# Where the second layer's modulation rows are made: all of them inside the differential attention

## The chip, the cores and the metric

One Trainium2 chip, one NeuronCore of it. The metric is the device time of one execution in microseconds (us), the median of the runs shown. The engines are named as in the profile: PE (matmul), PEld (its weight loads), DVE (VectorE), ACT (ScalarE), POOL (GpSimd), SP (SyncE, which here only issues DMAs).

## The reference

Two blocks in a row, each of two layers, on 256 tokens of width 1024, all in fp32. In the first block layer 0 is an mLSTM and neighbourhood attention mixer, layer 1 is differential attention; both layers go on with an attention over 256 memory tokens and a SwiGLU FFN of width 2816. The second block (convolutions, window and global attention, 16 experts) is modulated: of a vector `c` and a vector `c_ctx` it takes

```
sc  = silu(c);  scc = silu(c_ctx)
for i in range(2):                       # layers of the second block
    mods  = sc  @ ada_w[i] + ada_b[i]    # 1024 x 6144, split into six rows of 1024
    cmods = scc @ ada_w[i] + ada_b[i]
```

These `mods` depend on nothing that the first block computes, so the kernel can make them at any time ahead of the second block. The differential attention of the first block (8 heads, 256 queries, two maps per head) is

```
s = q . k * scale                        # per head two maps, 256 x 256 each
p = softmax(s);  a = p[0] - lam * p[1]
o = rms_norm(a @ v, subln_g) * (1 - lam_init)
out = o @ odd_w_out
```

## The kernel before

The program is one list of instructions per engine, written by hand, with semaphores between them; no scheduler reorders anything. Each engine takes its list strictly in order.

**Weights.** Everything that PE multiplies by comes from HBM in units of 1 MB (128 partitions x 4 x 512 fp32). `weight_plan` (L105) is the list of these units in the order in which SP loads them; SP issues load number u (L1089) as soon as unit u - 6 has been read by PE, because the first block has six raw slots (`RAW_SLOTS`, `slot_of`). SP also takes its list in order. A unit of a projection is split: ACT copies it, rounded, to one of four other slots (`split_through`, L1215), POOL subtracts this part from the unit in four pieces (L1130), and PE multiplies with three passes (L480 to L482). A unit of `ada_w`, the weights of the modulation, is not split: it is multiplied as it lies in its raw slot.

**Modulation rows.** For each layer there are three groups g of four columns blocks, each in two halves h: `ada_rows(l, g, h)` (L697 on, its matmul is L708) waits for four units, does 16 matmuls of 32 x 512, four of them side by side in the columns of the array, and sets all four units' slots free at its end. After h = 1 ACT copies the bank to `mods_rows` (`evac`, L1237), PE transposes it (`ada_T`, L721) and DVE adds the bias (`ada_T`, L1646). So a layer takes 24 units, 6 calls of `ada_rows` and 3 of `ada_T`. Before, layer 1 makes group 0 around the memory attention (one call ahead of it, one behind it) and groups 1 and 2 in the FFN, one call behind each of the first four gate and up blocks.

**Differential attention.** PE's loop has one step per head: scores of head i + 2 (L746), transposes of head i's weights (`turn`, L593, waits for DVE), sum of squares of head i - 2 (L753), values of head i - 1 (L604). ACT does the exponentials of head i (L1396), copies the values (L1406, L1409) and the transposed weights (L1237). DVE does the maxima of head i + 2 (L1923), the normalisation of head i (L1931 to L1937) and the root sums (L1951, L1953). Behind the last head come a square root, eight scalings (L1958), eight copies of ACT (L1423) and eight subtractions (L1962), and then `out_proj(("odd_out",))`. The four units of `odd_w_out` are loaded and split while the odd input projection ends.

## Time and profile before

| | us |
|---|---|
| median of 3 runs | 2703.64 (2700.6 to 2710.88) |
| profiled execution, its own time | 2697.06 |
| its span, first to last instruction | 2695.3 |
| first block, layer 1: differential attention, first score to first matmul of its output projection | 677.04 to 744.12 |
| memory attention, end of the query projection to first matmul of its output projection | 846.0 to 883.1 |
| gate and up blocks of the FFN, first matmul to first matmul of down | 918.33 to 1070.46 |

Over the whole span PE is busy 81%, DVE 28%, ACT 23%, POOL 27%. The profiled execution is 6.6 us under the median, so a sum made in its rows is carried over to the median as a difference. A row of the trace's timeline gives the start in us, the duration in us, engine, line and operation, and in brackets how long the engine was idle before and what ended that.

### The profile page before, as it was taken

Reading aid. Unit: us, or ns where it says so; the run is one execution under the profiler, and the core shown is the slowest. Engines: PE = TensorE matmul, PEld = TensorE weight load, DVE = VectorE, ACT = ScalarE, POOL = GpSimd, SP = SyncE. Lnnn points to the kernel's source line nnn. Section 1 sums busy time; section 2 is a strip of 40 time slices with the busy share of each in tenths; the row PEclk is TensorE's granted clock in tenths of the full one; section 3 lists DMA queues with packets and bytes.
Section 4 is the critical chain, followed back from the end, with each engine's and each line's share of the span. In section 5 each row is a group of like instructions: output and inputs, shape, how many; then the busy total and the mean of one; then the engine's idle time right before and its main releaser. Section 6 shows DMA issues by size and latency. Waiting matters only on the chain.

```text
span 2695.3 us, 30975 instructions
## 1 busy us (share of the span) xinstructions
PE 2194.5 (81%) x12020; PEld 1401.7 (52%) x12020; DVE 763.4 (28%) x1433; ACT 627.5 (23%) x896; POOL 732.2 (27%) x610
## 2 busy tenths in 40 slices
PE   7969889989597899899897999999969865555545
PEld 6838678878386788644544443344347531111111
DVE  4661221122722211255544021121165430000001
ACT  3524233433533234211421000000021310000000
POOL 6618257787163477700201000000001000000000
PEclk9979889989799899999797999999989878888887
DMA  7415468644045587522100999999953039999996
GB/s 253 134 37 188 152 223 304 223 156 164 32 156 172 188 293 246 201 104 78 47 32 32 369 409 410 410 410 410 408 189 125 22 153 409 409 409 410 409 409 252
DMA packets 220671, 635.90 MB, mean 236 GB/s; under 512 B 10040, under 2 KB 16440, under 8 KB 220424
## 3 DMA queue, kind: packets, MB, share of 16 engines
q1 hardware_dynamic: 217520, 623.79, 61.2%
q0 software_dynamic: 2880, 10.29, 1.5%
q8 instruction: 81, 1.33, 0.2%
q14 instruction: 38, 0.31, 0.0%
q10 hardware_dynamic: 152, 0.17, 0.0%
HBM read 633.17 MB, written 1.05 MB: 235 GB/s over the span
## 4 chain that ended last, share of the span: by engine, by line
PE 59%; DMA 19%; DVE 9%; SPq 4%; issue 3%; ACT 3%; POOL 2%; DVEq 0%; ACTq 0%
PE bank L974 11%; PE bank L480 8%; PE bank L482 8%; PE bank L481 8%; DMA ring<-in_w_gate 8%; PE bank L846 5%; DMA ring<-in_w_down 5%; SPq L1061 4%; PE bank L550 3%; DMA ring<-in_w_up 3%; PE bank L986 2%; POOL ring_r L1130 2%; PE bank L997 2%; PE bank L604 2%; DMA ring<-in_ffn_w_gu 2%
## 5 line engine op out<-in xcount | busy, mean ns | idle before, releaser
L1130 POOL TENSOR_TENSOR ring_r<-ring,ring_r 128x512 fp32r<-128x512 f32 (+1 forms) x544 | 668.0, 1277 | 388.3 <-ACT ring_r L1215 347.8
L974 PE MATMUL bank<-ring,arena 128*64 128x512 f32 (+1 forms) x3072 | 570.1, 679 | 236.5 <-DMA ring<-in_w_gate 81.8
L480 PE MATMUL bank<-ring_r 128*128 128x256 f32 (+1 forms) x1504 | 467.4, 311 | 53.5 <-DVEq L1633 27.2
L974 PEld LDWEIGHTS bank<-ring,arena 128*64 128x64 f32 (+1 forms) x3072 | 171.8, 137 | 617.2 <-issue 604.8
L1215 ACT ACTIVATE ring_r<-ring 128x2048 fp32r<-128x2048 f32 (+1 forms) x138 | 253.7, 1841 | 461.9 <-PE bank L482 227.1
L482 PE MATMUL bank<-xT_r,ring_r 128*128 128x256 f32 x1248 | 358.2, 287 | 0.0
L481 PE MATMUL bank<-ring_r 128*128 128x256 f32 x1248 | 356.8, 286 | 0.0
L480 PEld LDWEIGHTS bank<-ring_r 128*128 128x128 f32 x1504 | 293.2, 195 | 81.1 <-DVEq L1633 29.8
L482 PEld LDWEIGHTS bank<-xT_r,ring_r 128*128 128x128 f32 x1248 | 243.8, 195 | 0.0
L481 PEld LDWEIGHTS bank<-ring_r 128*128 128x128 f32 x1248 | 242.3, 194 | 0.9 <-issue 0.7
L1160 POOL TENSOR_TENSOR arena<-const 128x1024 f32<-128x1024 f32 x6 | 12.5, 2081 | 789.1 <-DVEq L1633 723.3
L2199 DVE TENSOR_TENSOR xT<-xT,bank 128x512 f32<-128x512 f32 x80 | 55.0, 687 | 529.8 <-PE bank L997 529.8
L1237 ACT ACTIVATE arena<-bank 128x512 f32<-128x512 f32 (+1 forms) x150 | 87.3, 582 | 269.5 <-PE bank L482 76.3
L846 PE MATMUL bank<-xT,ring 128*128 128x512 f32 (+1 forms) x384 | 132.7, 504 | 3.6 <-DVEq L1633 2.0
L846 PEld LDWEIGHTS bank<-xT,ring 128*128 128x128 f32 x384 | 72.6, 190 | 60.2 <-issue 51.9
L482 PE MATMUL bank<-ring_r 128*128 128x512 f32 x256 | 102.5, 400 | 0.0
L604 PE MATMUL bank<-arena 128*64 128x256 f32 (+1 forms) x304 | 91.6, 445 | 12.7 <-DVEq L1636 10.7
L593 PE MATMUL bank<-const,arena 128*128 128x128 f32 x272 | 49.7, 325 | 49.2 <-DVE arena L1738 29.0
L1613 ACT ACTIVATE arena<-bank 128x512 f32<-128x512 f32 x24 | 13.1, 595 | 325.5 <-PE bank L1016 325.5
L2211 DVE TENSOR_TENSOR arena<-bank,arena 128x512 f32<-128x512 f32 x24 | 15.5, 686 | 248.7 <-PE bank L974 248.7
L986 PEld LDWEIGHTS bank<-arena 128*128 128x128 f32 x640 | 76.3, 200 | 12.0 <-issue 12.0
L581 PE MATMUL bank<-arena 64*128 64x256 f32 (+1 forms) x256 | 77.1, 475 | 6.6 <-DVEq L1636 4.7
(270 smaller groups left out, 2477.4 us busy)
## 6 DMA issues: line engine op xcount, KB each, us to landing
ring<-in_w_gate SPq DMA_DIRECT2D x128, 1024.0 KB, 18.2
ring<-in_w_up SPq DMA_DIRECT2D x128, 1024.0 KB, 18.4
ring<-in_w_down SPq DMA_DIRECT2D x128, 1024.0 KB, 18.4
ring<-in_ada_w SPq DMA_DIRECT2D x48, 1024.0 KB, 6.4
ring<-in_ffn_w_gu SPq DMA_DIRECT2D x40, 1024.0 KB, 5.5
ring<-in_ffn_w_down SPq DMA_DIRECT2D x20, 1024.0 KB, 5.1
ring<-in_mem_wkv SPq DMA_DIRECT2D x16, 1024.0 KB, 5.1
ring<-in_w_in SPq DMA_DIRECT2D x16, 1024.0 KB, 14.2
```

The lines of the kernel that those rows point to most:

```text
L480: pe.matmul(dst, w_hi, v_hi, start=first, stop=False)
L481: pe.matmul(dst, w_lo, v_hi, start=False, stop=False)
L482: return pe.matmul(dst, w_hi, v_lo, start=False, stop=last)
L550: mm = pe.matmul(b[:, :], src(c, t), wb(c), start=(c == 0), stop=(c == KC - 1))
L604: mm = pe.matmul(b[p0:p0 + dv, 256 * i:256 * i + 256], u["v"][kb][:, i * dv:(i + 1) * dv], probsT_of(u)[:, kb, :], start=(kb == 0), stop=( ...
L846: mm = pe.matmul(b[:, 0:n], wb(c)[:, at:at + P], xT[:, c, 0:n], start=(c == 0), stop=(c == KC - 1))
L974: mm = pe.matmul(dst[nb][W * j:W * j + W, :], src[:, 2 * q + c, W * j:W * j + W], wide_of((u0 + k) % RING)[:, c, UN * nb:UN * nb + UN], st ...
L986: mm = pe.matmul(bank[6 + h][:, P * c:P * c + P], xhat[:, t, P * (4 * h + c):P * (4 * h + c) + P], moe_pick[:, t, :], start=(n == 0), stop ...
L1061: sp.dma_start(wide_of((v + k) % RING), view[:, 2 * q:2 * q + 2, :]).then_inc(ring_in[(v + k) % RING], 16)
L1130: pool.tensor_tensor(lo[:, c], whole[:, c], hi_of(u)[:, c, 0:n], ALU.subtract).then_inc(*signal("w_lo", (u, c)))
L1215: act.activation(hi_of(u)[:, 0:kc, 0:n_col], ring[:, slot, 0:kc, 0:n_col], ACT.Copy).then_inc(*signal("w_hi", u))
L1237: link(act.activation(dst, src, func))
```

## The change

The 24 units of layer 1's modulation move in `weight_plan` to the place between the units of `odd_w_in` and of `odd_w_out`. `ada_rows(1, ...)` is called in the first six steps of the differential attention, between the scores of head i + 2 and the transposes of head i; `ada_T(1, g)` in steps 2, 4 and 6. They use PE's banks 0 and 1, and the sums of squares, which alternated between these two, use bank 1 alone. ACT copies the three groups at the ends of steps 1, 3 and 5. The splits of `odd_w_out`, which ACT made ahead of the attention, are held back and made one at the end of each of the steps 6 to 9. From memory attention and FFN of layer 1 all of it is taken out; layer 0 stays.

```diff
@@ weight_plan
             matrix(("odd_in",), w["odd_w_in"][0])
+            for g in range(3):
+                for h in range(2):
+                    ada_half(1, g, h)
             matrix(("odd_out",), w["odd_w_out"][0])
...
-        for h in range(2):
+        for h in range(2 if layer == 0 else 0):
             ada_half(layer, 0, h)
...
-            if b // UN < 4:
+            if b // UN < 4 and layer == 0:
@@ PE
-                    b = open_bank(key, 5 + g) if g else dense_bank(key)
+                    b = open_bank(key, 0) if l else open_bank(key, 5 + g) if g else dense_bank(key)
...
-                b = open_bank(("modsT", l, g), 4)
+                b = open_bank(("modsT", l, g), 1 if l else 4)
...
-                        b = open_bank(("ss", u["n"]), u["n"] % 2)
+                        b = open_bank(("ss", u["n"]), 1)
...
                             diff_scores(diff_units[i + 2])
+                        if i in (2, 4, 6):
+                            ada_T(1, i // 2 - 1)
+                        if i < 6:
+                            ada_rows(1, i // 2, i % 2)
                         if i < C_HEADS:
                             turn(diff_units[i])
@@ ACT
+                    hold[0] = place[unit_at[("odd_out", 0, 0)]]
...
                             evac_T(diff_units[i - 1])
+                        if i in (1, 3, 5):
+                            g = i // 2
+                            act.wait_ge(*full(("modsT",) + ((0, 2), (0, 1), (1, 0))[g]))
+                            evac(("ada", 1, g), mods_rows[g % 2])
+                            done("mods_rows", (1, g))
+                        if 5 < i < C_HEADS + 2:
+                            hold[0] += 1
+                            split_through(hold[0])
+                    hold[0] = len(split_units)
@@ DVE
                             diff_maxima(diff_units[i + 2])
+                        if i in (2, 4, 6):
+                            ada_T(1, i // 2 - 1)
```

On SP, the loads of layer 1 from the odd input projection to the end of gate and up stand in this order before:

```order
L1089 DMA ring<-in_odd_w_in 128x4x512 x12
L1089 DMA ring<-in_odd_w_out 128x4x512 x4
L1089 DMA ring<-in_mem_wkv 128x4x512 x8
L1089 DMA ring<-in_mem_wq 128x4x512 x4
L1089 DMA ring<-in_ada_w 128x4x512 x8
L1089 DMA ring<-in_mem_wo 128x4x512 x4
L1089 DMA ring<-in_ffn_w_gu 128x4x512 x4
L1089 DMA ring<-in_ada_w 128x4x512 x4
L1089 DMA ring<-in_ffn_w_gu 128x4x512 x4
```

And so now, down to the last gate and up unit of full width:

```order
L1098 DMA ring<-in_odd_w_in 128x4x512 x12
L1098 DMA ring<-in_ada_w 128x4x512 x24
L1098 DMA ring<-in_odd_w_out 128x4x512 x4
L1098 DMA ring<-in_mem_wkv 128x4x512 x8
L1098 DMA ring<-in_mem_wq 128x4x512 x4
L1098 DMA ring<-in_mem_wo 128x4x512 x4
L1098 DMA ring<-in_ffn_w_gu 128x4x512 x20
```

The 24 loads stand together, between the loads of `odd_w_in` and of `odd_w_out`, and none is left between the loads of memory attention and FFN.

On PE, the end of step 1 and step 2 of the differential attention before (L593 turns head i, L604 are values, L746 scores, L753 the sum of squares; in brackets what the instruction waits for):

```order
L593 MATMUL bank6<-const,arena 128x128 [waits bank_free6,probs]
L593 MATMUL bank6<-const,arena 128x128 x3
L604 MATMUL bank7<-arena 128x256 [waits bank_free7,probsT]
L604 MATMUL bank7<-arena 128x256
L746 MATMUL bank4<-arena 128x256 [waits bank_free4]
L746 MATMUL bank4<-arena 128x256
L746 MATMUL bank5<-arena 128x256 [waits bank_free5]
L746 MATMUL bank5<-arena 128x256
L593 MATMUL bank6<-const,arena 128x128 [waits bank_free6,probs]
L593 MATMUL bank6<-const,arena 128x128 x3
L753 MATMUL bank0<-arena,const 128x256 [waits bank_free0,ssq]
```

The same place now, from the scores of step 2 on (L749 scores, L724 the transposes of the modulation rows, L711 the matmuls of `ada_rows`, L596 turn, L756 sum of squares, L607 values):

```order
L749 MATMUL bank4<-arena 128x256 [waits bank_free4]
L749 MATMUL bank4<-arena 128x256
L749 MATMUL bank5<-arena 128x256 [waits bank_free5]
L749 MATMUL bank5<-arena 128x256
L724 MATMUL bank1<-const 128x128 [waits bank_free1,mods_rows]
L724 MATMUL bank1<-const 128x128 x3
L711 MATMUL bank0<-ring,const 32x512 [waits raw_in2,raw_in1,raw_in3,raw_in0,bank_free0]
L711 MATMUL bank0<-ring,const 32x512 x15
L596 MATMUL bank6<-const,arena 128x128 [waits bank_free6,probs]
L596 MATMUL bank6<-const,arena 128x128 x3
L756 MATMUL bank1<-arena,const 128x256 [waits bank_free1,ssq]
L607 MATMUL bank7<-arena 128x256 [waits bank_free7,probsT]
```

The matmuls of `ada_rows`, with a wait for four loads at their head, now stand ahead of the transposes of head i, and everything of that head on PE is queued behind them.

On ACT, the end of step 5, step 6 and the head of step 7 now (L1406 exponentials, L1416 and L1419 copies of values, L1246 copies of transposed weights and of modulation rows, L1224 a split):

```order
L1246 ACTIVATE arena<-bank 128x512 [waits act_step,bank_full6,bank_full7]
L1246 ACTIVATE const<-bank 128x512 [waits act_step,bank_full0,bank_full1]
L1406 ACTIVATE arena,small<-bank,small 128x256 [waits act_step,nmax]
L1406 ACTIVATE arena,small<-bank,small 128x256 [waits act_step] x3
L1416 ACTIVATE x<-bank 128x256 [waits act_step,bank_full7]
L1419 ACTIVATE arena<-bank 128x256 [waits bank_full1]
L1246 ACTIVATE arena<-bank 128x512 [waits act_step,bank_full6,bank_full7]
L1224 ACTIVATE ring_r<-ring 128x2048 [waits act_step,raw_in4,half_read]
L1406 ACTIVATE arena,small<-bank,small 128x256 [waits nmax]
```

The copy of the modulation rows (`const<-bank`) stands ahead of the exponentials of head 6, and the first split of `odd_w_out` ahead of those of head 7; before, neither stood in this loop.

## Rows read from the trace of the kernel before

**Rows 1.** The profile's page: the span, and the chain by engine.
```profile
span 2695.3 us, 30975 instructions
PE 59%; DMA 19%; DVE 9%; SPq 4%; issue 3%; ACT 3%; POOL 2%; DVEq 0%; ACTq 0%
```
**Rows 2.** Busy time by stretch, differential attention: window, length, engines, PEclk, DMA, GB/s.
```profile
706.00:712.00 6.00, 5.69 (x18) 3.80 (x18) 5.12 (x11) 1.92 (x7) 0.00 (x0) 0.51 0.00 0
712.00:718.00 6.00, 1.96 (x10) 1.45 (x10) 5.50 (x12) 4.65 (x15) 0.00 (x0) 1.00 0.00 1
sum 67.10, PE 36.70 PEld 24.94 DVE 53.13 ACT 36.34 POOL 8.18; mean PE 4.08 PEld 2.77 DVE 5.90 ACT 4.04 POOL 0.91
```
**Rows 3.** Timeline of PE in the differential attention, and its output projection's start.
```profile
681.67 3.35 PE L746 MATMUL bank<-arena 64*128 64x256 f32 x8 [2.56 <-ACTq L1399]
712.44 0.66 PE L593 MATMUL bank<-const,arena 128*128 128x128 f32 x4 [0.74 <-DVE arena L1937]
744.12 0.79 PE L480 MATMUL bank<-ring_r 128*128 128x512 f32 x1 [10.47 <-DVE x_r L1962]
```
**Rows 4.** Busy time of L708 alone, one call: window, length, PE, PEld, PEclk, DMA, GB/s.
```profile
846.00:849.70 3.70, 3.64 (x32) 0.94 (x32) 1.00 0.65 200
```
**Rows 5.** Timeline of PE in gate and up, and what PE waited for there.
```profile
918.33 0.58 PE L480 MATMUL bank<-ring_r 128*128 128x256 f32 x1 [2.57 <-DVEq L1633]
943.33 3.64 PE L708 MATMUL bank<-ring,const 128*32 128x512 f32 x32
946.90 0.66 PE L721 MATMUL bank<-const 128*128 128x128 f32 x4
1019.05 0.35 PE L480 MATMUL bank<-ring_r 128*128 128x256 f32 x1 [1.36 <-issue]
1070.46 0.48 PE L480 MATMUL bank<-ring_r,arena_r 128*128 128x512 f32 x1
PE bank L480 <- POOL ring_r L1130: 4.4, 8, 0.6
```
**Rows 6.** Timeline of ACT, PE and DVE around the memory attention.
```profile
846.14 0.60 ACT L1237 ACTIVATE arena<-bank 128x512 f32<-128x512 f32 x1 [2.28 <-PE bank L482]
849.60 1.13 PE L581 MATMUL bank<-arena 128*128 128x256 f32 x4
861.79 1.91 ACT L1215 ACTIVATE ring_r<-ring 128x2048 fp32r<-128x2048 f32 x1 [1.88 <-DMA ring<-in_mem_wo]
864.36 1.91 ACT L1215 ACTIVATE ring_r<-ring 128x2048 fp32r<-128x2048 f32 x1 [0.66 <-DMA ring<-in_mem_wo]
880.85 0.42 DVE L1753 TENSOR_TENSOR x_r<-bank,ring_r 128x256 fp32r<-128x256 f32 x1
883.06 0.50 PE L480 MATMUL bank<-ring_r 128*128 128x512 f32 x1
```
**Rows 7.** Timeline of SP and ACT: four loads issued together, the splits at their landing.
```profile
883.19 0.37 SPq L1089 DMA_DIRECT2D ring<-in_mem_wo  x1
888.52 1.92 ACT L1215 ACTIVATE ring_r<-ring 128x2048 fp32r<-128x2048 f32 x1 [16.50 <-DMA ring<-in_mem_wo]
891.20 1.92 ACT L1215 ACTIVATE ring_r<-ring 128x2048 fp32r<-128x2048 f32 x1 [0.77 <-DMA ring<-in_mem_wo]
897.99 1.92 ACT L1215 ACTIVATE ring_r<-ring 128x2048 fp32r<-128x2048 f32 x1 [0.79 <-DMA ring<-in_ffn_w_gu]
```
**Rows 8.** Timeline of DVE and POOL: the same operations beside POOL's work and without it.
```profile
860.56 0.62 DVE L1738 TENSOR_SCALAR arena<-arena,small 128x256 f32<-128x256 f32 x2
867.67 2.47 DVE L1738 TENSOR_SCALAR arena<-arena,small 128x256 f32<-128x256 f32 x2
133.58 10.09 POOL L1130 TENSOR_TENSOR ring_r<-ring,ring_r 128x512 fp32r<-128x512 f32 x8 [11.36 <-ACT ring_r L1215]
136.27 1.37 DVE L1753 TENSOR_TENSOR x_r<-x,ring_r 128x256 fp32r<-128x256 f32 x1
151.40 0.42 DVE L1753 TENSOR_TENSOR x_r<-x,ring_r 128x256 fp32r<-128x256 f32 x1
```

More of the change, by code:

```diff
@@ L780, in _ @@
                     pe.wait_ge(*after("sc_silu", 0))
-                ada_rows(layer, 0, 0)
+                    ada_rows(layer, 0, 0)
                 pe.wait_ge(*after("proj", ("mem_q", layer, 1, "out", 1)))
                 attend(mem_units(layer))
-                ada_rows(layer, 0, 1)
+                if layer == 0:
+                    ada_rows(layer, 0, 1)
                 pe.wait_ge(*after("oT", (f"mem{layer}", X_HEADS - 1)))
@@ L792, in _ @@
                     project_T(("up", layer, b), x_parts, width)
-                    if b < 4:
+                    if layer == 0 and b < 4:
                         ada_rows(layer, 1 + b // 2, b % 2)
-                    if b in (0, 2):
+                    if layer == 0 and b in (0, 2):
                         ada_T(layer, b // 2)
-                ada_T(layer, 2)
+                if layer == 0:
+                    ada_T(layer, 2)
                 def hidden_ready(c):
@@ L1446, in _ @@
                 hold[0] = len(split_units)
-                if layer:
-                    act.wait_ge(*full(("modsT", 0, 2)))
                 follow(("mem_q", layer, 1))
-                evac(("ada", layer, 0), mods_rows[0])
-                done("mods_rows", (layer, 0))
+                if layer == 0:
+                    evac(("ada", layer, 0), mods_rows[0])
+                    done("mods_rows", (layer, 0))
                 roots(n0 + 1, ("mem_o", layer, 0), ("mem_o", layer, 1))
@@ L1472, in _ @@
                             act.activation(hi, product, ACT.Copy).then_inc(*signal("h_hi", (layer, i)))
-                        if b in (1, 3):
+                        if layer == 0 and b in (1, 3):
                             g = 1 + b // 2
@@ L1476, in _ @@
                                 act.wait_ge(*full(("modsT", layer, 0)))
-                            elif layer:
-                                act.wait_ge(*full(("modsT", 0, 1)))
                             evac(("ada", layer, g), mods_rows[g % 2])
@@ L1982, in _ @@
                             done("hid", (layer, i))
-                        if k // 2 in (0, 2):
+                        if layer == 0 and k // 2 in (0, 2):
                             ada_T(layer, k // 4)
-                ada_T(layer, 2)
+                if layer == 0:
+                    ada_T(layer, 2)
                 residual_norm(n0 + 2, ("down", layer))
```

## The prediction, made before the changed kernel ran

> **What bounds the kernel now.** I read the page first: the chain that ended last lies 59% on PE and 19% on DMA [rows 1]. That is an average, so I then took the three stretches that the change touches, each by its own windows and timeline.
>
> In the differential attention PE is not the bound. Of 67.10 us PE is busy 36.70 and DVE, the busiest, 53.13 [rows 2]; the heads go at some 6 us each by the chain ACT, DVE, PE, and no DMA moves anything (0.00 of the DMA in the windows shown). The reader is to see two things there: PE has 30.4 us to spare, and its granted clock goes up and down, 0.51 in one stretch and 1.00 in the next [rows 2]. Head 5 is turned at 712.44, and the output projection starts at 744.12, after 10.47 us in which PE waits for DVE [rows 3].
>
> In gate and up, from 918.33 to 1070.46, PE is the bound: it waits in all 4.4 us for POOL's splits and once 1.36 us [rows 5]. One call of `ada_rows` there holds PE for 3.64 us at clock 1.00 [rows 4, 5]. The memory attention has such a call in front and one behind, and in its middle ACT stands still for loads of `mem_wo` that wait behind the modulation's units [rows 6].
>
> **What is taken away.** *FFN:* four calls at 3.64 are 14.6 us of a PE that is the bound; three transposes of 0.66, about half of each beside other matmuls, 1.1; the 4.4 of waiting for POOL and the 1.36 should go too, because they come from weights that land late behind the modulation's loads [rows 5]. Sum 21.5; if those waits are POOL's own pace, 15.7. POOL, ACT and SP then have nothing but the FFN's own units to serve, and I see nothing new that ends last.
>
> *Memory attention:* the last copy of the queries ends at 846.74 and the scores start at 849.60, behind the call: 2.7 us. ACT's two splits in the middle wait 1.88 and 0.66 for loads that will have landed long before: 2.5. DVE's last piece ends at 881.27 and the output projection starts at 883.06: 1.7 [rows 6]. Sum 7.0, between 4 (if DVE's slow stretch beside POOL takes back the middle part) and 7. The other half of `mem_wo` is split late as well, after ACT waited 16.50 for it [rows 7]; what PE loses by that is not in a row, between 0 and 2, and I take 1.
>
> So 29.5 us go, with 20 and 32 as ends.
>
> **What is added.** In the differential attention 24 units have to pass through six raw slots, four at a time. Four slots are loaded ahead, two more land in the first step. From there each step has the same form: at the end of a call four slots come free, SP issues four loads, and the next call needs the first two of them (the other two of its four came with the batch before). [rows 7] show such a batch: four loads from 883.19 on, behind a call that ended then; the first is split at 888.52, the second at 891.20, the fourth at 897.99. So a call starts 8.1 us after the one before ended. PE's slack does not help: everything of head i on PE is queued behind the call, and ACT's exponentials of heads 2, 4 and 6 behind the copy of modulation rows that follows a call.
>
> How long a call takes depends on the clock. It was 3.64 at clock 1.00 [rows 4]; at the lower level, which is 1.2 GHz instead of 2.4, it would be 7.3. No row shows a call after a long wait. Between calls PE now has some 3.5 us of work and the rest idle; in this attention the clock has fallen in stretches of that kind, and come back after a busy one [rows 2]. I take the middle, 5.5, and keep 3.64 and 7.3 as ends. The Trainium skill (TensorE: Matmul & The Clock Gate, section "HAM oscillation — how this bites in real kernels") describes a loop of short runs of matmuls with waits for DMA between them, in which each wait gives the clock back and each run begins at the low level. That rule speaks against this change, and the trace agrees as far as the 0.51 of [rows 2] goes; by it no call but the first has its 3.64.
>
> The first call comes behind the scores of head 2, which ended at 685.02 [rows 3]. The 8.18 us of POOL in this stretch [rows 2] were splits of `odd_w_out` at its start, beside which DVE is slower, and ACT had one more split there; both move away. I take 1.5 us for that (between 0 and 3): the call runs from 683.5 to 687.2, with the clock still up. Five more steps of 8.1 + 5.5 = 13.6 end the last call at 755.2. Head 5 is turned then instead of at 712.44: 42.8 us late.
>
> Behind it the loop has its old length and three extras: ACT's copy of modulation rows ahead of the exponentials of head 6, a split of 1.9 ahead of those of head 7, and a normalisation of head 7 beside POOL, where the two `tensor_scalar` took 2.47 instead of 0.62 [rows 8]. ACT and DVE wait in that loop anyway, so I count 2.5 of their 4.5. Then the four splits reach POOL so late that its last 5 us run beside the eight scalings, which read two tensors of SBUF; such an operation took 1.37 beside POOL and 0.42 without it [rows 8]. About 3.4 us of overlap cost 2.4. Sum of the tail 4.9, between 1 and 8.
>
> The attention is 47.7 us longer; with a call at 3.64 and a short tail 34, with calls of 7.3 and a long tail 63.
>
> **Sum.** 47.7 - 29.5 = 18.2 us more. Against the profiled execution, 2697.06, that is 2715.3. This execution lay 6.6 under the median of the runs, so the forecast for the median is 2703.64 + 18.2, about 2722.
>
> What PE computes is the same as before; what the change gives back is PE's time where PE is the bound, and what it pays is DMA latency where no transfer ran before.
>
> **Rivals.**
>
> *The refill goes at full clock and without a gap (no change).* If the activity of the calls keeps the clock up, a step is 8.1 + 3.64 = 11.7, the last call ends at 745.9, and with 2.5 of tail the cost is 36, the net +6.5. If loads also follow each other at the 2.7 us of [rows 7], 10.8 a step, the last call ends at 741, the cost is 31.5, the net +2. I put this rival at 2708. For it: PE's work between two calls may keep the idle time short. Against: the fallen clock in the same loop. By the fit in the Trainium skill (DMA: Bandwidth & Descriptors, section "Anatomy of one DMA — SWDGE (gpsimd) path"), 2.0 us and then the bytes at 436 GB/s, which is made for another issuing engine, 1 MB lands after 4.4 us and the next 2.4 later, 6.8 instead of 8.1; this estimate from that page would take 6.5 us off the five steps and leave about +12. The rows have 8.1, and they decide.
>
> *PE's slack hides it (faster).* The place is the wait for loads at the head of each call. If the four units were always there, six calls of 3.64, 21.8 in all, would fit into PE's 30.4 idle us, the heads would grow by perhaps 4 and the tail by 4.9, and the net would be 9 - 29.5 = -20.5, that is 2683. It decides from the point where four units arrive in a head's 6 us. For it speaks the idle PE, and that no other DMA runs; against it that four loads need 14.8 us from the issue to the split of the fourth [rows 7], and that only six slots exist.
>
> *Worse than forecast.* The clock stays low through all calls (a step of 15.4, 767.8 for the last, cost 60 with the tail), and in gate and up only PE's own 15.7 us come back, 4 to 7 in the memory attention: net +36, 2740.
>
> **How the numbers follow.** A measurement of this kernel can tell about 0.5%, 13.5 us, from no change. Forecast (2722, own range 2712 to 2731) 0.55; full clock 0.28; hidden 0.07; worse 0.10. Faster by over 0.5% is the hidden case and a rest, 0.08. Within 0.5% are nearly all of the full clock case and the quarter of the forecast that lies under 2717: 0.38. Slower 0.54. The range for 8 in 10 runs from 2703, which takes in most of the full clock case, to 2738.
>
> **What would show it.** Right: in the changed profile the calls of `ada_rows` in the attention start some 13 us apart from the second on, each with an idle time in front that a load of `ada_w` ends; SP's issues of `ada_w` come in fours behind each call; the granted clock is under 1.00 between the calls; the attention takes about 115 us instead of 67; gate and up take about 131 instead of 152, with no wait for POOL at the heads of blocks; scores of the memory attention follow the queries at once. Wrong: calls that follow the heads at 6 us (the slots do not bind); calls of 3.64 throughout (the clock term is 9 us too large); a FFN that gains only 15 us, with POOL as the releaser; or a stretch elsewhere that moves at all, since layer 0 and the second block should only shift.

## The result and the profile after

The changed kernel takes 2724.84 us (median of 5 runs, 2722.24 to 2728.20) against 2703.08 for the kernel before, run beside it. The medians lie 21.8 us apart; the ratio of the two on record is 1.0068, with a 95% interval of [1.0052, 1.0085], which is 14 to 23 us. The prediction was 2722 us, with 0.54 on slower by over 0.5%.

The profiled execution took 2722.24 us. The page, to be held against [rows 1]: the span is 25.1 us longer, and the shares of the chain have hardly moved, so the page alone does not say where the time went.

```profile
span 2720.4 us, 30976 instructions
PE 59%; DMA 19%; DVE 10%; SPq 4%; issue 3%; ACT 3%; POOL 2%; DVEq 0%; ACTq 0%; POOLq 0%
```

Stage by stage it does (us, each stage from its first matmul to that of the next; lines have moved by some ten, L708 is now L711):

| stage | before | after | change | forecast |
|---|---|---|---|---|
| all up to the differential attention | 677.0 | 683.6 | +6.5 | 0 |
| differential attention | 67.1 | 118.2 | +51.2 | +47.7 |
| its output projection to the end of the queries | 102.0 | 101.7 | -0.3 | 0 |
| memory attention | 37.0 | 30.4 | -6.6 | -7.0 |
| `mem_o` projection and norm | 35.3 | 35.4 | +0.1 | -1.0 |
| gate and up | 152.1 | 125.2 | -27.0 | -21.5 |
| the rest | 1624.8 | 1626.0 | +1.1 | 0 |

In the first line PE does the same work on both sides. In the thirteen profiles taken of the changed kernel and its variants the attention starts between 679.5 and 685.2, most of them near 683, and at 684.3 in e1 below, whose code up to there is that of the kernel before. So the profiled execution of the kernel before was a quick one in its first part, and the 25.1 us of the two spans hold 6.5 that are not the change's. The three stretches that the change touches sum to +17.7 with the `mem_o` line, where 18.2 was forecast.

The differential attention of the changed kernel, cut at the beginnings and ends of its calls. The columns are the stretch, its length, then busy time and instructions of PE, PEld, DVE, ACT and POOL, the granted clock, the DMA share and GB/s:

```profile
core 0: us, PE busy (x) PEld busy (x) DVE busy (x) ACT busy (x) POOL busy (x), PEclk, DMA share, GB/s
683.57:690.78 7.21, 5.02 (x25) 3.29 (x25) 4.78 (x12) 3.84 (x14) 0.00 (x0) 0.89 0.52 187
690.78:696.98 6.20, 6.20 (x34) 1.42 (x34) 3.60 (x10) 0.67 (x4) 0.00 (x0) 0.58 0.01 3
696.98:705.04 8.06, 1.66 (x13) 1.08 (x13) 1.55 (x3) 0.60 (x1) 0.00 (x0) 0.86 0.87 306
705.04:710.94 5.90, 5.89 (x33) 1.52 (x34) 0.00 (x0) 0.00 (x0) 0.00 (x0) 0.61 0.80 293
710.94:719.08 8.14, 4.29 (x21) 2.78 (x21) 3.56 (x10) 6.41 (x20) 0.00 (x0) 1.00 0.87 307
719.08:724.42 5.34, 5.34 (x33) 1.63 (x34) 0.00 (x0) 0.00 (x0) 0.00 (x0) 0.68 0.87 319
683.57:801.80 118.23, 69.82 (x348) 32.97 (x348) 55.20 (x107) 43.90 (x105) 20.06 (x16) 0.74 0.63 225
```

From the second row on every second row is a call, and the row behind it the time until the next call. Between the end of a call and the start of the next lie 8.06, 8.14, 8.03, 7.97 and 8.08 us; the calls take 6.20, 5.90, 5.34, 5.85, 5.33 and 5.89 where the same call took 3.64 at clock 1.00 [rows 4]. While a call runs, the granted clock is 0.58 to 0.68, and DVE and ACT have nothing to do from the second call on. The length of a call times its granted clock is 3.6 us in all three, the 3.64 of full clock again. The clock does not fall in the same place in all of them; the third call in three parts:

```profile
719.08:719.90 0.82, 0.82 (x8) 0.31 (x12) 0.00 (x0) 0.00 (x0) 0.00 (x0) 0.99 1.05 390
719.90:723.00 3.10, 3.10 (x20) 1.09 (x16) 0.00 (x0) 0.00 (x0) 0.00 (x0) 0.50 1.05 386
723.00:724.42 1.42, 1.42 (x13) 0.23 (x6) 0.00 (x0) 0.00 (x0) 0.00 (x0) 0.89 0.37 133
```

This call, which PE reached after 2.98 us without work, begins at the high level of 2.4 GHz, falls to the low one of 1.2 and rises at its end; the fifth (after 2.80 us) does the same. The second, fourth and sixth, after 5.1 to 6.4 us, begin at 0.50, and so does the first, which has no idle time just ahead of it. PE's busy time has grown by 33.1 [rows 2], and all of DVE's is still 55 of 118 us.

What ended PE's idle time in this stretch (us in all, times, longest):

```profile
PE bank L711 <- DMA ring<-in_ada_w: 22.4, 5, 6.4
PE bank L483 <- DVE x_r L1980: 13.1, 1, 13.1
```

Five of six calls wait for a load. The loads are issued in fours behind each call. The first two of such a batch (issued at 697.05 and 697.46, shortest, median and longest time from issue to landing):

```profile
DMA to landing us min/median/max: 5.1/6.3/7.4
```

The second landed at 704.9 and the call started at 705.04. This is the forecast's mechanism: PE cannot start before the second load of a batch that was issued when the call before ended.

Gate and up, before and after, at some stretches (columns as above; the first fence is the kernel before, the second the changed one):

```profile
918.33:930.00 11.67, 11.67 (x79) 11.67 (x80) 0.00 (x0) 0.00 (x0) 11.67 (x11) 0.78 0.20 60
975.50:988.00 12.50, 11.25 (x90) 10.60 (x89) 1.54 (x3) 7.21 (x6) 11.82 (x11) 1.00 1.02 362
1050.00:1070.40 20.40, 20.40 (x177) 20.40 (x176) 2.80 (x5) 9.55 (x9) 19.07 (x23) 1.00 0.69 242
```

```profile
969.28:981.00 11.72, 11.71 (x87) 11.72 (x88) 0.00 (x0) 3.80 (x3) 11.72 (x11) 0.86 0.27 86
1020.00:1050.00 30.00, 30.00 (x259) 30.00 (x258) 2.84 (x5) 12.65 (x11) 27.12 (x23) 1.00 0.57 184
```

After the change PE runs through gate and up without a wait, 259 matmuls in 30 us. Before, the 12.5 us behind a call held 90; at the pace of the third row (177 in 20.4) they would have held 108. One of the waits of the kernel before, between two matmuls that follow each other (timeline of PE):

```profile
949.16 0.28 PE L482 MATMUL bank<-xT_r,ring_r 128*128 128x256 f32 x1
950.06 0.39 PE L480 MATMUL bank<-ring_r 128*128 128x256 f32 x1 [0.62 <-POOL ring_r L1130]
```

### The profile page after: what moved, and what is told of

Read it like the earlier page. It is cut to its first block, busy times and chain, and to the rows that moved or that the text cites. A ratio compares the mean times of both kernels' runs of the same rounds, so it can differ in the third digit from the quotient of the medians.

```text
span 2720.4 us, 30976 instructions
## 1 busy us (share of the span) xinstructions
PE 2205.2 (81%) x12020; PEld 1405.3 (52%) x12020; DVE 763.7 (28%) x1433; ACT 628.1 (23%) x896; POOL 730.7 (27%) x610
## 4 chain that ended last, share of the span: by engine, by line
PE 59%; DMA 19%; DVE 10%; SPq 4%; issue 3%; ACT 3%; POOL 2%; DVEq 0%; ACTq 0%; POOLq 0%
PE bank L983 11%; DMA ring<-in_w_gate 8%; PE bank L483 8%; PE bank L485 8%; PE bank L484 8%; PE bank L855 5%; DMA ring<-in_w_down 4%; SPq L1070 4%; PE bank L553 3%; DMA ring<-in_w_up 3%; PE bank L995 2%; PE bank L1006 2%; POOL ring_r L1139 2%; PE bank L607 2%; PE bank L711 2%
## 5 line engine op out<-in xcount | busy, mean ns | idle before, releaser
L1224 ACT ACTIVATE ring_r<-ring 128x2048 fp32r<-128x2048 f32 (+1 forms) x138 | 253.5, 1841 | 409.7 <-PE bank L485 280.1
L1246 ACT ACTIVATE arena<-bank 128x512 f32<-128x512 f32 (+1 forms) x150 | 87.2, 582 | 292.8 <-PE bank L485 96.4
L607 PE MATMUL bank<-arena 128*64 128x256 f32 (+1 forms) x304 | 91.6, 445 | 13.2 <-DVEq L1652 11.3
L995 PE MATMUL bank<-arena 128*128 128x128 f32 x640 | 78.6, 286 | 3.8 <-DVE arena L2196 3.8
## 6 DMA issues: line engine op xcount, KB each, us to landing
ring<-in_w_gate SPq DMA_DIRECT2D x128, 1024.0 KB, 18.2
```

Of the source, the lines that this page charges most:

```text
L607: mm = pe.matmul(b[p0:p0 + dv, 256 * i:256 * i + 256], u["v"][kb][:, i * dv:(i + 1) * dv], probsT_of(u)[:, kb, :], start=(kb == 0), stop=( ...
L995: mm = pe.matmul(bank[6 + h][:, P * c:P * c + P], xhat[:, t, P * (4 * h + c):P * (4 * h + c) + P], moe_pick[:, t, :], start=(n == 0), stop ...
L1224: act.activation(hi_of(u)[:, 0:kc, 0:n_col], ring[:, slot, 0:kc, 0:n_col], ACT.Copy).then_inc(*signal("w_hi", u))
L1246: link(act.activation(dst, src, func))
```

## The experiments

All kernels were timed beside runs of the kernel before; the ratio is to those, with its 95% interval. "Waits" is PE's idle time that a load of `ada_w` ended in the differential attention, of one profiled execution.

| kernel | median us | ratio | attention | waits |
|---|---|---|---|---|
| before | 2703 to 2706 | 1 | 67.1 | none |
| after | 2724.84 | 1.0068 [1.0052, 1.0085] | 118.2 | 22.4 |
| e1 rows left out | 2674.42 | 0.9888 [0.9870, 0.9905] | 68.3 | none |
| e2 the same, splits held back | 2674.81 | 0.9898 [0.9878, 0.9918] | 67.9 | none |
| e3 six calls on resident units | 2692.27 | 0.9947 [0.9929, 0.9964] | 85.3 | none |
| e4 every second head, group 2 in the FFN | 2703.94 | 0.9993 [0.9982, 1.0005] | 82.2 | 2.8 |
| e5 e4 in halves | 2701.57 | 0.9989 [0.9978, 1.0000] | 84.5 | 8.7 |
| e6 six calls, every second head | 2690.51 | 0.9947 [0.9935, 0.9959] | 87.1 | 16.7 |
| e7 after, extra matmuls | 2725.46 | 1.0080 [1.0063, 1.0096] | 120.2 | 17.3 |
| e8 after, half the bytes | 2705.98 | 1.0003 [0.9993, 1.0013] | 100.0 | 9.7 |
| e9 after, ten slots | 2702.89 | 0.9993 [0.9983, 1.0003] | 97.5 | 7.6 |
| e10 e6, ten slots | 2684.31 | 0.9926 [0.9913, 0.9940] | 75.8 | none |
| e11 e10, whole calls | 2683.69 | 0.9922 [0.9909, 0.9936] | 79.4 | none |
| e12 e10, one split moved | 2679.96 | 0.9909 [0.9892, 0.9927] | 71.7 | none |

### e1 and e2: the gain by itself, and the place of the splits

```diff
@@ weight_plan
-            for g in range(3):
-                for h in range(2):
-                    ada_half(1, g, h)
             matrix(("odd_out",), w["odd_w_out"][0])
@@ PE, differential attention
-                        if i in (2, 4, 6):
-                            ada_T(1, i // 2 - 1)
-                        if i < 6:
-                            ada_rows(1, i // 2, i % 2)
@@ ACT (e1 only; e2 keeps these lines)
-                    hold[0] = place[unit_at[("odd_out", 0, 0)]]
...
-                        if 5 < i < C_HEADS + 2:
-                            hold[0] += 1
-                            split_through(hold[0])
```

> Layer 1's 24 units, its six calls and three transposes are left out altogether (the second layer takes the first layer's modulation), and odd_w_out is split where it was before the change. What is left is the gain alone. Theory 'gain': the differential attention is as before the change (67), the memory attention is 6.5 shorter, gate and up 27 shorter: 2703 - 33 = 2670. Rival 'only PE's own time comes back' (the waits for POOL in gate and up and the stalls in the memory attention are POOL's and DVE's own pace): 2703 - 15.7 - 4 = 2683.

> As e1, but the four splits of odd_w_out are held back to the ends of steps 6 to 9, as in the changed kernel. Theory 'tail': the splits beside head 7 and the eight scalings cost 2 to 5 us by themselves: 2673 to 2675, the scalings above 5 us instead of 3.2. Rival: they are hidden, since ACT and POOL have time there: equal to e1 within 1 us.

e1 leaves out layer 1's modulation rows, so its output is not that of the program; it stands for the time alone. It gives the gain as 31 us (2705.72 to 2674.42, interval 26 to 35), where 33 were expected. In its trace the memory attention takes 30.3 and gate and up 126.2, close to the 30.4 and 125.2 of the changed kernel, so the second theory, by which only PE's own time comes back, falls. Between e1 and the changed kernel lie 50.4 us of time and 49.9 us of differential attention: all that the change pays is there.

e2 cannot be told from e1 by its time: the two intervals overlap, and four runs of each do not settle 2 to 5 us. The traces say more. The eight scalings of its tail and those of e1 (timeline of DVE, start and duration):

```profile
740.26 6.36 DVE L1962 SCALAR_TENSOR_TENSOR x<-x,lam,arena 128x256 f32<-128x256 f32 x8 [2.11 <-ACT arena L1427]
```

```profile
746.65 3.26 DVE L1957 SCALAR_TENSOR_TENSOR x<-x,lam,arena 128x256 f32<-128x256 f32 x8 [2.04 <-ACT arena L1422]
```

The price of the late splits is there, 3.1 us, as the tail theory says, and yet the attention is as long as in e1 (67.9 and 68.3). What e2 pays at the end e1 pays earlier, above all at the start, where POOL's splits stand beside DVE's first heads: the first head is turned 7.5 us after the attention's start in e2 and 9.5 in e1. So these two profiles go with the rival: moving the splits costs nothing on balance.

### e3: no loads between the calls

```diff
@@ weight_plan
-            for g in range(3):
-                for h in range(2):
-                    ada_half(1, g, h)
+            ada_half(1, 0, 0)
@@ ada_rows
-                ws = [weights(key + (h, j)) for j in range(4)]
+                ws = [weights((key + (h, j)) if l == 0 else ("ada", 1, 0, 0, j)) for j in range(4)]
```

> All six calls stay where the change put them, but read the four units of the first call, so nothing is loaded between calls (the other 20 units are left out, the rows are wrong for them). Theory 'refill': without loads a step is as long as PE's work in it, 4.6 of a head + a call of 3.6 to 5.5, some 8 to 10 instead of 13.8; six steps 12 to 24 longer than before the change, tail 4: attention 83 to 95, in all 2703 - 33 + 16 to 28, about 2686 to 2698. Rival 'order on PE': the heads wait for the call and the copies of rows whatever the loads, a step stays near 13, about 2718. Rival 'PE's idle time takes the calls': steps of 6, attention 72, about 2676.

The attention falls from 118.2 to 85.3, the time to 2692. The first three calls (timeline of PE):

```profile
691.45 5.87 PE L709 MATMUL bank<-ring,const 128*32 128x512 f32 x32
698.91 3.64 PE L709 MATMUL bank<-ring,const 128*32 128x512 f32 x32
707.66 3.64 PE L709 MATMUL bank<-ring,const 128*32 128x512 f32 x32
```

Two things are to be seen: the calls come 6.5 to 8.8 us apart, 7.6 on the mean, instead of 13.8, and from the second on they take 3.64, all without a load to wait for. This is the theory of the refill. The rest, 17 us over e1, is what six calls cost PE and the chain of ACT, DVE and PE in six neighbouring heads even when their data is there.

### e4 and e5: a call in every second head

```diff
@@ PE, differential attention (e4)
-                        if i in (2, 4, 6):
-                            ada_T(1, i // 2 - 1)
-                        if i < 6:
-                            ada_rows(1, i // 2, i % 2)
+                        if i in (4, 8):
+                            ada_T(1, i // 4 - 1)
+                        if i in (0, 2, 4, 6):
+                            ada_rows(1, i // 4, i // 2 % 2)
@@ PE, differential attention (e5 against e4)
-                            ada_rows(1, i // 4, i // 2 % 2)
+                            ada_rows(1, i // 4, i // 2 % 2, range(2))
                         if i < C_HEADS:
                             turn(diff_units[i])
                         if i >= 2:
                             square_sums(diff_units[i - 2])
+                        if i in (0, 2, 4, 6):
+                            ada_rows(1, i // 4, i // 2 % 2, range(2, 4))
```

> Groups 0 and 1 are made in steps 0, 2, 4 and 6 of the differential attention (one call in every second head), group 2 stays in the FFN behind the third and fourth gate and up block as before the change. Theory 'refill': two heads take 12 us, a refill 8.1, so no call waits more than a us or two; the attention pays 4 calls of which half is hidden, 8 to 12, and 2 to 4 of tail; 6.6 of the memory attention and 13.5 of gate and up come back: 2693 to 2699, faster than both. Rival 'order on PE': each call costs its whole 5.5 to 6 and its wait, 28 with the tail, less 20: about 2711.

> As e4 (calls in steps 0, 2, 4, 6; group 2 in the FFN), but each call is cut in two: eight matmuls between the scores and the turn, eight behind the sum of squares. In e4 DVE waited some 2 us per call for the sum of squares, because the whole call of 3.64 stood ahead of a turn that PE could have done after 2.5 us. Theory 'place in the step': with 1.82 ahead of the turn nothing waits; the attention falls from 82.2 to 74 to 76, in all 2696 to 2698. Rival 'PE's time': four calls need their 14 to 21 us wherever they stand, 2703 again.

e4 cannot be told from the kernel before, and misses both its expectations. One call alone waits for a load, 2.8 us, as the refill theory had it. No single term made the miss; each was a little worse than taken. The attention is 15.1 longer than before, at the upper end of 10 to 16; the memory attention gives back 5.3 instead of 6.6 and gate and up (140.3) 11.9 instead of 13.5; and the kernel before ran at 2705.72 beside it, where 2703 was taken. The stages sum to -2.1 us. The two calls left in gate and up cost 14.1 there, against e1.

In e5 the halves stand where PE was idle, but the attention does not shorten (84.5). The second half of e5's first call and the first half of its second (timeline of PE):

```profile
691.04 1.92 PE L711 MATMUL bank<-ring,const 128*32 128x512 f32 x16
701.50 3.64 PE L711 MATMUL bank<-ring,const 128*32 128x512 f32 x16 [4.94 <-DMA ring<-in_ada_w]
```

The slots are set free at the end of the second half, 692.97, and the next call starts 8.5 us behind it: a call that is drawn out holds its slots longer, and the refill that e4 had nearly hidden is back, 8.7 us of waits instead of 2.8. The theory of the place in the step did not come true. That the slots are the reason is an argument here; e10 and e11, with more slots, try it.

### e6: all six calls, in every second head

```diff
@@ PE, against e5
-                        if i in (0, 2, 4, 6):
+                        if i in (0, 2, 4, 6, 8):
...
+                    ada_rows(1, 2, 1)
                     pe.wait_ge(*after("y_lo", ("diff", C_HEADS - 1)))
                     out_proj(("odd_out",))
@@ ACT, behind the eight copies
+                    hold[0] = len(split_units)
+                    split_through(place[unit_at[("odd_out", 0, 1)]])
+                    act.wait_ge(*full(("modsT", 1, 0)))
+                    evac(("ada", 1, 2), mods_rows[0])
+                    done("mods_rows", (1, 2))
+                    split_through(place[unit_at[("odd_out", 1, 1)]])
```

> All six calls in the attention, but in every second step: halves as in e5 in steps 0, 2, 4, 6 and 8, the sixth behind the last sum of squares, where PE waits 13 us for DVE; the splits of odd_w_out behind ACT's last copies. Theory 'refill': no two calls are closer than 12 us except the last two, so the refill of 8.1 is hidden; attention 67 + 8 as in e5 + 3 to 6, since the first split of odd_w_out comes late; all of the gain of e1 (31): 2705 - 31 + 11 to 14 = 2685 to 2688, faster than both kernels. Rival 'the tail is the critical part': the sixth call waits its 8.1 and takes 5.9, and odd_w_out lands 10 behind it: 10 us more, 2696.

2690.51, a little above the expected 2685 to 2688, and 0.53% faster than before. Its attention, 87.1, is 6 above the 78 to 81 of the forecast. The waits of PE show why it is not less: all five later calls start 8.0 to 8.5 us after the end of the one before, and four of them wait visibly for a load. The rival's tail is there in part too: the sixth call ends at 767.8, and the output projection starts 2.6 us behind it, when ACT's second split of `odd_w_out` is done. (The profiled execution, 2696.45, is the slowest of the six.)

```profile
PE bank L711 <- DMA ring<-in_ada_w: 16.7, 4, 5.5
```

### e7: is a call slow because of the clock?

```diff
@@ ada_rows
+                if l and h == 0:
+                    for _ in range(4):
+                        pe.matmul(b[:, :], ident, kT[:, 0:2, :].rearrange("p a b -> p (a b)"), start=True, stop=True)
                 ws = [weights(key + (h, j)) for j in range(4)]
```

> The changed kernel with four extra 128 x 512 matmuls ahead of the first, third and fifth call (they fill PE's idle time before the wait for loads; the call then overwrites their bank, so the result stays). Theory 'clock': a call is slow because PE was idle ahead of it; the third and fifth fall from 5.34 to about 3.7, the second, fourth and sixth, without extra matmuls, stay at 5.9; 3 to 5 us less in the attention, 2720 to 2722. Rival 'loads': a call is slow because four loads land in the ring while it reads it; the third and fifth stay at 5.3 and the time at 2725 or above.

The second and third call, and the extra matmuls ahead of the third (L710), in the timeline of PE, and below them the same stretches by windows:

```profile
707.32 5.41 PE L714 MATMUL bank<-ring,const 128*32 128x512 f32 x32 [6.31 <-DMA ring<-in_ada_w]
717.74 5.29 PE L710 MATMUL bank<-arena,const 128*128 128x512 f32 x8
722.96 3.64 PE L714 MATMUL bank<-ring,const 128*32 128x512 f32 x32
```

```profile
717.74:722.96 5.22, 5.22 (x11) 1.91 (x9) 2.16 (x6) 2.29 (x9) 0.00 (x0) 0.67 1.05 391
722.96:726.60 3.64, 3.64 (x34) 1.01 (x34) 0.00 (x0) 0.00 (x0) 0.00 (x0) 1.00 0.66 241
```

The first, third and fifth call, behind extra matmuls, take 3.64 each; the others 5.41, 5.39 and 5.83. The call at 3.64 has the DMA at 241 GB/s beside it, so loads that land meanwhile do not make a call slow: that rival falls. The changed kernel had shown the other half: its first call took 6.20 with the DMA at 3 GB/s. The clock does it. But the time does not move: the extra matmuls run at 0.67 themselves and end at 722.96, some 2.2 us after the loads would have let the call go (the second one needed landed at 720.6), and the 1.7 won in the call are gone. I had expected 3 to 5 us less; here the low level is paid by the extra matmuls instead of by the call.

### e8: half the bytes

```diff
@@ ada_half
-            units.append((("ada", layer, g, h, j), ada[:, UK * h:UK * h + UK, UN * c:UN * c + UN]))
+            units.append((("ada", layer, g, h, j), ada[:, UK * h:UK * h + (2 if layer else UK), UN * c:UN * c + UN]))
```

> The changed kernel with loads of half the bytes for layer 1's units (each unit's first two of four rows of blocks; the calls multiply these twice, so the rows are wrong, and PE's work stays). Theory 'bytes': a landing is some 2.5 us plus 2.7 per MB; the second landing comes 5.2 instead of 7.9 after the issue, a step is 11.1 instead of 13.8, five steps 13 us shorter: about 2711. Rival 'fixed latency': the 5.2 to the first landing is not bytes; the second lands at 6.5, five steps 7 us shorter: about 2718.

The first two loads of a batch, from issue to landing, and PE's waits:

```profile
DMA to landing us min/median/max: 4.0/4.4/4.9
```

```profile
PE bank L711 <- DMA ring<-in_ada_w: 9.7, 5, 3.9
```

The first landing comes 4.0 us after the issue instead of 5.1, the second 4.9 after its own instead of 7.4. A call starts 5.5 to 5.6 us after the end of the one before instead of 8.1. That is the theory of the bytes, 12.5 us in five steps; the other 5.8 of the 18.3 by which the attention is shorter are calls that take less, 3.64 for two of them. PE waits less ahead of them on the whole, but the idle time just ahead of a call does not decide alone: the one behind 0.29 us took 4.94, the one behind 2.61 took 3.64. 2706 is below both expectations, because both left out that the calls could become shorter as well.

### e9 to e12: ten slots

```diff
@@ slots of the units (e9, and e10 to e12)
+                if not n_ada:
+                    last4 = [b for b in split_units if b < u][-HI_SLOTS:]
+                    ten = [RAW_AT + (p + i) % RAW_SLOTS for i in range(RAW_SLOTS)] + [HI_AT + place[b] % HI_SLOTS for b in last4]
...
+                slot = ten[n_ada % len(ten)]
@@ ACT, e10 against e6
-                    split_through(place[unit_at[("odd_out", 0, 1)]])
...
+                    hold[0] = len(split_units)
+                    split_through(place[unit_at[("odd_out", 0, 1)]])
                     act.wait_ge(*after("rms", "diff"))
@@ e12 against e10
-                    split_through(place[unit_at[("odd_out", 0, 1)]])
+                    split_through(place[unit_at[("odd_out", 0, 0)]])
                     act.wait_ge(*after("rms", "diff"))
```

> The changed kernel with ten slots for layer 1's units instead of six: the four slots of the rounded copies, idle in the attention, take units too. Calls and their places stay. Theory 'slots': loads then follow one another at the 2.7 us of the trace, four units 10.8; the last call ends 57 to 60 us after the attention's start instead of 82, the attention is 94 to 97 instead of 118, in all 2702 to 2705. Rival 'latency whatever the slots' (each call waits for loads issued at the end of the one before): step 13.8, 2725.

> As e6 (halves of calls in steps 0, 2, 4, 6, 8, the sixth behind the last sum of squares), with the ten slots of e9 and the first two splits of odd_w_out ahead of ACT's square root. Theory 'slots': in e6 four of six calls still waited 8.1 us after the one before, 16.7 us of waiting; with ten slots no call waits, the attention falls from 87 to 74 to 78, in all 2680 to 2684. Rival 'PE and DVE in the step': the heads grow by the calls' 11 to 20 us anyway, 2688 to 2691 as e6.

> As e10, but the five calls in the loop whole, between the scores and the turn, instead of in halves. Theory 'place in the step': a whole call of 3.64 stands ahead of a turn that could go after 2.5 us, DVE waits some 2 us for the sum of squares at each of five calls: 5 to 10 us above e10. Rival 'only the slots count' (in e5 the halves only held the slots longer): equal to e10 within 2 us.

> As e10, but only one split of odd_w_out stands ahead of ACT's square root, the second behind the eight copies. In e10 the two splits made the square root start at 746.2 though DVE had its sums at 744.4 and the eight scalings beside POOL took 6.34 us instead of 3.26. Theory 'tail': the square root is 1.5 to 2 us earlier, the scalings 2 us shorter; the attention falls from 75.8 to 71 to 73, in all 2680 to 2682. Rival 'hidden' (as e2 against e1, where the splits' place did nothing): 2684 as e10.

e9 is the changed kernel with nothing but more slots, and it takes back the whole loss: 2702.89, as expected. Its last call ends 61.2 us after the attention's start, a little over the 57 to 60 expected and against 82.0 in the changed kernel, and three calls wait instead of five; three of the six take 3.64 again:

```profile
PE bank L731 <- DMA ring<-in_ada_w: 7.6, 3, 4.2
```

With ten slots and calls in every second head (e10) no call waits; 2684.31 is at the upper end of what was expected. Against e6 it also has its first two splits in another place, so its 6 us are not the slots' alone; e9 is the run with nothing else changed. e11, with whole calls, has the same time, and its attention is 3.6 longer in its one profile, of its slowest run; 5 to 10 us were expected, so the halves do next to nothing.

e10 still held a loss in its tail. The eight scalings of e10, of e12, and the attention of e12 by windows:

```profile
749.41 6.34 DVE L2004 SCALAR_TENSOR_TENSOR x<-x,lam,arena 128x256 f32<-128x256 f32 x8 [5.10 <-ACT arena L1463]
```

```profile
746.58 4.62 DVE L2004 SCALAR_TENSOR_TENSOR x<-x,lam,arena 128x256 f32<-128x256 f32 x8 [2.80 <-ACT arena L1463]
682.23:753.94 71.71, 53.93 (x345) 25.31 (x345) 52.27 (x106) 39.63 (x103) 5.14 (x4) 0.92 0.96 352
```

With one split less ahead of the square root DVE waits 2.8 instead of 5.1, and the scalings take 4.62. The attention is 4.1 shorter and the time 2679.96, at the lower end of what was expected. The times alone do not part e12 from e10, as their intervals overlap; the traces, one of each, show where the 4 us lie. e12 is 0.91% faster than the kernel before, where the changed kernel was 0.68% slower. It carries six calls in 71.7 us, 3.4 more than e1 without any. The last row shows what this rests on: the DMA is busy 0.96 of the stretch, 0.63 in the changed kernel. The 24 units are moved in the same stretch as in the change that lost some 20 us.

## Why the prediction came out as it did, step by step

The time and the sign were forecast, 2722 against 2724.84, and what bounds the attention was forecast too. That the sum came so close is in part luck: the attention cost 3.5 us more than its term, gate and up gave back 5.5 more, the memory attention and `mem_wo` together 1.5 less, and these cancel to the half us between 17.7 and 18.2. Of the ends, the 32 of what is taken away is more than its terms give (21.5, 7 and 2 make 30.5).

- **A step of 8.1 + 5.5.** Measured: 8.06 and 5.66 on the mean of the last five, 13.7. The wait is what [rows 7] had shown at another place. Shown by e3 (no loads: 7.6 a step), e8 (half the bytes: 10.2) and e9 (more slots). The estimate from the page of the Trainium skill that the prediction named (DMA: Bandwidth & Descriptors), 6.8 us from the issue to the second landing, is not what these loads of SP do: they took 7.8 (0.4 to the second issue and 7.4 from there).
- **The clock.** The middle of 3.64 and 7.3 was a choice between two rows, and the calls took 5.3 to 6.2. e7 shows that it is the clock and not the loads. Where the clock would be low was partly wrong: a sign named was a clock under 1.00 between the calls; it was 0.86, 1.00, 0.86, 1.00 and 0.86 there, and the low level lies mostly in the calls themselves. The Trainium skill (TensorE: Matmul & The Clock Gate, section "HAM oscillation — how this bites in real kernels") has it that in a loop of short bursts with waits for DMA every burst begins at the low level. The trace agrees in four of the six calls; the third and fifth, behind waits of 2.98 and 2.80, begin at 0.99 and 1.00 and fall to 0.50 on the way, and cost 1.7 more than at full clock all the same. In e7 the calls that follow other matmuls have 1.00 throughout.
- **The first call at 3.64, with the clock still up.** Wrong: 6.20 at clock 0.58. PE had been busy for 5.02 of the 7.21 us ahead of it, at 0.89; why the clock fell there is not shown, only that with the extra matmuls ahead of it (e7) this call took 3.64. It started 7.2 us after the attention's start, where 6.5 was forecast. Together 3.3 us, nearly the whole of the 3.5 by which the attention was longer than forecast.
- **The tail of 4.9.** 36.2 from the end of the last call, 31.7 before, so 4.5. The scalings beside POOL took 5.87 instead of 3.25, the forecast's 2.4 and a little. e2 adds that the early splits cost 2.0 at the start, where the prediction booked 1.5, so this is in good part a term that moves rather than one that is added.
- **Gate and up, 21.5.** This is the step that failed: 27.0 came back. Calls and transposes held PE for 15.9, as forecast (15.7); the waits, 5.8 by the listed idle times, cost some 11. An idle time in the profile runs from the end of one matmul to the start of the next, and a matmul that lasts 0.28 starts 0.12 behind its neighbour: a wait of 0.62, as the one shown at 950.06, delays the next start by 0.78, and delays under 0.16 are not listed at all. Counted from start to start, the waits at POOL and the one of 1.36 are 7.2 instead of 5.8; some twenty starts 0.19 to 0.38 after the one before, around calls and changes of bank, add 2.4; and the low clock at the beginning, 0.78 for 11.7 us against 0.86 after the change, adds 1.0. That is 10.6; the remaining half us I have not located.
- **Memory attention 7.0 and the late half of `mem_wo` 1.** 6.6 and nothing (inside the bounds of 4 to 7 and 0 to 2).
- **The rival by which PE's slack hides it** named the right condition, four units in time, and e3 gives it that condition. Its price was wrong: the attention then grows by 17, not by 9, since PE's 30 idle us do not lie where the calls stand; with the calls in every second head, e12 pays 3.4 over e1. Its point of decision, four units in a head's 6 us, cannot be met: at the 2.7 us per load of these traces four need 10.8. A call in every second head, with ten slots, meets it (e10, e12).
- **A stretch elsewhere that moves** was named as a sign against the prediction. The 6.5 us ahead of the attention did move, though PE does the same work there on both sides; since e1, with the code of the kernel before up to there, stands at 684.3, it belongs to the one execution that was profiled before, not to the change.

## What to carry to other kernels

Work that is fed by DMA and frees its buffers at its end can pay the latency of the next batch each time, though engines and queues are idle: here it was 8 us ahead of each of five calls. Count whether the slots hold the next batch beside the one in use before moving such work under a loop. The same move with ten slots instead of six alone took the loss back (e9); with a call in every second head and the splits placed anew as well, 0.68% slower became 0.91% faster (e12). Where an engine is the bound, price its waits from start to start of its instructions, not by the idle time between overlapping ones.

## What the runs showed of the hardware

- A load of 1 MB issued by SP into an idle queue landed after 5.1 us and those behind it every 2.7; one of 0.5 MB after 4.0 and then every 1.3. So the first landing holds some 3 us that do not depend on the bytes (an estimate from these two: 0.5 MB less is 1.1 us less).
- A call of 32 matmul records takes 3.64 at clock 1.00 and 5.3 to 6.2 in the changed kernel, at 0.58 to 0.68. There the calls behind 5.1 to 6.4 us of idle PE began at 0.50, those behind 2.8 to 3.0 at 0.99 and 1.00 and fell to 0.50 on the way; the idle time alone does not order the calls (e8: 4.94 behind 0.29, 3.64 behind 2.61). Extra matmuls put ahead of a call ran at 0.67 themselves (5.29 us for eight records), and the call behind them took 3.64, so filling a wait won nothing here.
- DVE's eight scalings, which read two tensors of SBUF, took 3.26 alone and 5.87 to 6.36 beside POOL's subtractions. The Trainium skill (GPSIMD Engine Reference, section "1. Specifications") names instructions of DVE with two inputs in SBUF among those that contend with GpSimd; these rows agree.
